# Expert weights in transfers of 2 MB, with 3 MB of them loaded ahead

### What does this kernel compute?

```python
def expert_choice_moe(h, w_router, b_router, w_gate_e, w_up_e, w_down_e):
    logits = jnp.einsum('bsd,de->bse', h, w_router) + b_router
    probs = jax.nn.softmax(logits, axis=-1)
    vals, idx = lax.top_k(jnp.swapaxes(probs, 1, 2), cap)          # cap = 32 tokens
    xe = jax.vmap(lambda hb, ib: hb[ib])(h, idx)
    a = jnp.einsum('becd,edf->becf', xe, w_gate_e)                 # 16 x 1024 x 2048
    u = jnp.einsum('becd,edf->becf', xe, w_up_e)                   # 16 x 1024 x 2048
    y = jnp.einsum('becf,efd->becd', jax.nn.silu(a) * u, w_down_e) # 16 x 2048 x 1024
    ...                                                            # scatter-add of y * vals
```

### What was edited?

There are 8 cells of 2 MB in place of 16 of 1 MB, with 16 KB in one run per partition and per row of the transfer. For gate and up weights a partition now holds two neighbouring rows of the matrix, so the features of `x` are taken in pairs in the transposes, in the gather and in the constants of the second norm; for the down weights a partition holds four rows. TensorE reports a cell as used once per 2 MB. Of the last expert's down weights, 2 MB go to `XB` and 1 MB to `late_down`, at the end of the first stage; both were idle during the experts. For that, some buffers of the first stage are laid together, the copy of `gate_f` moves ahead into the router's part, and in the first stage VectorE's `modulation(2)` and a half of `low("uf", 0)` move forward. The next block's first weights wait for the last use of their own ring slot, no longer for the end of all down products.

```diff
-NCELL = 16
+NCELL = 8
...
+    EARLY = 20
+    cell = [ring_cells[0], AC, A56, w_o_areas[0], ring_cells[1], w_o_areas[1], ring_cells[2], HT]
+    late_down = rows[:, row_at["gate_m"][0]:row_at["gate_m"][0] + 2048]
...
             if 0 <= n - plan.slab0["lru_x"] < NSLOT:
-                after = plan.done("experts_last", E_SIZE + L_DOWN)
+                used = {0: 16, 4: 12, 6: 22}[FROM_RING[n % NSLOT]]
+                after = plan.batch0["experts_last"] + cell_batch(L_CELLS, used)
...
+        def expert_cell(i, pair, half=False):
+            j, e = i % 12, 2 * pair + i // 12
+            if j < 8:
+                w = w_gate_e if j < 4 else w_up_e
+                src = w[bass.ds(e * D + (j % 4) * 256, 256), :]
             else:
-                src = w_down_e[bass.ds(e * DE + (j - 16) * 256, 256), :].rearrange("(p k) n -> p (k n)", p=P)
-                dst = cell[i % NCELL][:, :]
-            sp.dma_start(dst, src).then_inc(cell_loaded[i % NCELL], 16)
+                src = w_down_e[bass.ds(e * DE + (j - 8) * 512, 512), :]
+            src = src.rearrange("(p k) n -> p (k n)", p=P)
+            at = 2048 if half else 0
+            sp.dma_start(cell[i % NCELL][:, at:4096], src[:, at:4096]).then_inc(cell_loaded[i % NCELL], 16)
+
+        def early_cells():
+            src = w_down_e[NE * DE - DE:NE * DE - DE + 1024, :].rearrange("(c p k) n -> p c (k n)", c=2, p=P)
+            sp.wait_ge(products_done, plan.done("maskT", 0))
+            sp.dma_start(XB[:, :], src[:, 0, :]).then_inc(early_loaded[0], 16)
+            sp.wait_ge(S["gate_rows"], 2)
+            sp.dma_start(late_down, src[:, 1, 0:2048]).then_inc(early_loaded[1], 16)
...
+        early_cells()
-        for i in range(NCELL, 48):
+        for i in range(NCELL, 24):
             sp.wait_ge(products_done, cell_used(i, 0))
             expert_cell(i, 0)
...
+        def paired_chunk(a, c):
+            return a[:, P * (c - c % 2):P * (c - c % 2) + 2 * P].rearrange("p (f q) -> p q f", q=2)[:, c % 2, :]
...
-                for k in range(DC):
-                    w = cell_ready(pe, 24 * pos + 8 * part + k, pair)
-                    for j in range(4):
-                        last = mm(b[32 * j:32 * j + 32, :], xe_now[:, k, :], w[:, 512 * j:512 * j + 512],
+                for c in range(DC // 2):
+                    w = cell_ready(pe, 12 * pos + 4 * part + c, pair)
+                    for q in range(2):
+                        k = 2 * c + q
+                        for j in range(4):
+                            col0 = 2048 * q + 512 * j
+                            last = mm(b[32 * j:32 * j + 32, :], xe_now[:, k, :], w[:, col0:col0 + 512],
...
                     batch(last)
...
+        low("uf", 0, which=(0,))
         modulation(0)
         modulated_gain(g_mix, (0,), 8, "g_norm_mix")
-        low("uf", 0)
+        low("uf", 0, which=(1,))
...
+            if s == 7:
+                modulation(2)
             low(f"in{s + 1}", 0)
...
-            if s == 7:
-                modulation(2)
```

More of the change, by code:

```diff
@@ L109, in col, with paired @@
         return a.T
+    def paired(a):
+        return a.reshape(-1, P, 2).transpose(1, 0, 2).reshape(P, -1)
     parts = {"c": col(v("c"))}
@@ L115, in column_inputs @@
         parts[name] = col(v(name))
+    b_ada = v("b_ada").reshape(-1)
+    parts["b_ada"] = np.concatenate([col(b_ada[:3 * D]), paired(b_ada[3 * D:5 * D]), col(b_ada[5 * D:])], 1)
+    parts["g_norm_moe"] = paired(v("g_norm_moe"))
     return pack(parts)
@@ L238, in make_plan @@
     p.add("gather0", "WW")
-    cells = "A" * 7 + "W"
+    cells = "A" * 3 + "W"
     one = cells + cells + "W" + "WW" + "WW" + cells + "A"
@@ L336, in network @@
     x = sb("x", [P, TT, D])
-    xn = twinned("xn", [P, TT, D])
+    XA, A56 = twinned("XA", [P, 4096]), twinned("A56", [P, 4096])
+    xn = XA[:, 0:2048].rearrange("p (t d) -> p t d", t=TT)
+    twins["xn"] = twins["XA"][:, 0:2048].rearrange("p (t d) -> p t d", t=TT)
+    twins["A8"] = twins["XA"][:, 2048:4096]
+    twins["A5"], twins["A6"] = twins["A56"][:, 0:2048], twins["A56"][:, 2048:4096]
     HT = twinned("HT", [P, 4096])
@@ L340, in network @@
     AB, AC = twinned("AB", [P, 4096]), twinned("AC", [P, 4096])
-    A = [twinned(f"A{i}", [P, 2048]) for i in range(9) if i not in (1, 2, 7)]
-    A[1:1] = [AC[:, 0:2048], AC[:, 2048:4096]]
-    A.insert(7, HT[:, 0:2048])
+    A3, A4 = (twinned(f"A{i}", [P, 2048]) for i in (3, 4))
+    XB = twinned("XB", [P, 4096])
+    A0, mod_acc = XB[:, 0:2048], XB[:, 2048:4096]
+    twins["A0"] = twins["XB"][:, 0:2048]
+    A = [A0, AC[:, 0:2048], AC[:, 2048:4096], A3, A4, A56[:, 0:2048], A56[:, 2048:4096], HT[:, 0:2048],
+         XA[:, 2048:4096]]
     w_router = sb("w_router_sb", [P, DC, NE])
@@ L361, in network @@
     eps_col = sb("eps_col", [P, 1])
-    mod_acc = sb("tmp", [P, 2048])
     tmp = [mod_acc[:, 512 * i:512 * i + 512] for i in range(4)]
@@ L510, in network @@
     root = [xn_flat[:, 512 * i:512 * i + 512] for i in range(4)] + [tmp[2]]
[L511 to L516, removed]
+    w_o_areas = [AB if len(split_areas(f"w_o{h}", 0)) == 1 else XA for h in range(2)]
+    ring_cells = [ring[(plan.slab0[name] + s) % NSLOT] for name, s in (("conv_out", 1), ("w_o0", 0), ("w_o1", 0))]
+    FROM_RING = {(plan.slab0[name] + s) % NSLOT: i for name, s, i in (("conv_out", 1, 0), ("w_o0", 0, 4), ("w_o1", 0, 6))}
+    EARLY = 20
+    cell = [ring_cells[0], AC, A56, w_o_areas[0], ring_cells[1], w_o_areas[1], ring_cells[2], HT]
     assert len(cell) == NCELL
+    late_down = rows[:, row_at["gate_m"][0]:row_at["gate_m"][0] + 2048]
+    assert row_at["gate_f"][0] == row_at["gate_m"][0] + D
     def hidden_tiles(n):
@@ L579, in network @@
     cell_loaded = [sem(f"cell_loaded{i}") for i in range(NCELL)]
+    early_loaded = [sem(f"early_loaded{i}") for i in range(2)]
     mod_loaded = {i: sem(f"mod_loaded{i}") for i in sorted(set(MOD_CELLS))}
@@ L642, in network @@
              "zeroed", "sel_ready", "sel_prob_ready", "xe_ready", "w_scaled", "slots_ready", "e_y_ready", "rows_out", "bias_in",
-             "lam_exp_in", "lam_exp_out", "sp_ready", "ua_ready", "tanh_done", "decay_done", "mult_in",
+             "lam_exp_in", "lam_exp_out", "sp_ready", "gate_rows", "ua_ready", "tanh_done", "decay_done", "mult_in",
              "mult_out", "scan_done", "lru_ready", "qk_ready", "relu_used", "att_in", "att_exp",
@@ L666, in norm_no @@
         return k + 1 if k <= 2 else k
[L668 to L671, removed]
+    E_SIZE, E_GATE, E_UP, E_SCAT, E_GATHER, E_HT, E_DOWN, E_OUT = 18, 3, 7, 8, 9, 11, 16, 17
+    L_HT, L_DOWN, L_OUT = 9, 14, 15
+    E_CELLS = [list(range(8)) + list(range(13, 17))] * 2
+    L_CELLS = [E_CELLS[0], list(range(8)) + list(range(11, 15))]
     def split_norm(k):
@@ L677, in cell_batch, with cell_ready @@
     def cell_batch(where, i):
-        return E_SIZE * (i // 24) + where[i // 24][i % 24] + 1
-    def cell_ready(eng, i, pair):
+        return E_SIZE * (i // 12) + where[i // 12][i % 12] + 1
+    def cell_ready(eng, i, pair, m=0):
+        if m == 1 or m == 2:
+            eng.wait_ge(early_loaded[m - 1], 16)
+        if m == 1:
+            return XB
         eng.wait_ge(cell_loaded[i % NCELL], 48 * pair + 16 * (i // NCELL + 1))
@@ L771, in _ @@
         w_gate_e, w_up_e, w_down_e = dram("w_gate_e"), dram("w_up_e"), dram("w_down_e")
[L773 to L778, removed]
-                dst = cell[i % NCELL][:, :]
-            else:
-                src = w_down_e[bass.ds(e * DE + (j - 16) * 256, 256), :].rearrange("(p k) n -> p (k n)", p=P)
-                dst = cell[i % NCELL][:, :]
-            sp.dma_start(dst, src).then_inc(cell_loaded[i % NCELL], 16)
+        def expert_cell(i, pair, half=False):
[3 more added lines that the diff above has]
+                src = w[bass.ds(e * D + (j % 4) * 256, 256), :]
+            else:
+                src = w_down_e[bass.ds(e * DE + (j - 8) * 512, 512), :]
[8 more added lines that the diff above has]
+            sp.dma_start(late_down, src[:, 1, 0:2048]).then_inc(early_loaded[1], 16)
         def cell_used(i, pair):
@@ L788, in cell_used @@
                 return plan.batch0["experts"] + cell_batch(E_CELLS, i - NCELL) + pair * 2 * E_SIZE
[L789 to L794, removed]
+            return plan.batch0["experts"] + cell_batch(E_CELLS, i + 24 - NCELL) + (pair - 1) * 2 * E_SIZE
         load("conv_out", 1, two_halves(slot("conv_out", 1), k_rows(dram("w_conv_out"), 512, 512), 512))
@@ L797, in _ @@
         dense("w_o1", dram("w_o"), 1, 512)
[L798 to L801, removed]
+        for i in range(NCELL):
+            if i == 0:
                 sp.wait_ge(products_done, plan.done("conv_out", 3))
-            if i == 5:
+            if i == 1:
                 sp.wait_ge(S["z_ready"], 4)
-            if i in (7, 11):
-                sp.wait_ge(products_done, plan.done("w_o0" if i == 7 else "w_o1b", 0))
+            if i in (3, 5):
+                sp.wait_ge(products_done, plan.done("w_o0" if i == 3 else "w_o1b", 0))
```

(69 more changed lines are left out.)

### Where does the old version spend its time?

How to read it: one execution, slowest core, us unless ns; L and a number is a source line. 1 busy time by engine, 2 the same in 40 slices (tenths; PEclk the granted TensorE clock), 3 DMA queues, 4 the chain that set the end, 5 groups by cost and what they waited for, 6 DMA issues and landing times.

```text
span 2725.2 us, 35237 instructions
## 1 busy us (share of the span) xinstructions
PE 2389.8 (88%) x14411; PEld 1698.2 (62%) x14412; DVE 1341.1 (49%) x1880; ACT 787.0 (29%) x1102; POOL 22.7 (1%) x40
## 2 busy tenths in 40 slices
PE   5999777767777777779999999999999999999998
PEld 4998312112222222129889998888968888887887
DVE  5755100000000000016677776777687778777776
ACT  3332000000000000014444334434374334345432
POOL 1000000000000000000000000000000000000000
PEclk8999777777777777779999999999999999999999
DMA  9946899999999999995534555555414555552553
GB/s 386 344 172 266 339 421 422 422 422 422 421 422 422 422 422 422 421 379 202 188 128 155 185 185 171 185 185 201 141 47 155 186 179 201 190 174 80 181 191 118
DMA packets 246422, 720.21 MB, mean 264 GB/s; under 512 B 11256, under 2 KB 129032, under 8 KB 193712
## 3 DMA queue, kind: packets, MB, share of 16 engines
q1 hardware_dynamic: 244400, 708.88, 68.2%
q0 software_dynamic: 1920, 9.88, 0.9%
HBM read 717.65 MB, written 3.16 MB: 264 GB/s over the span
## 4 chain that ended last, share of the span: by engine, by line
PE 56%; DMA 22%; SPq 10%; issue 8%; DVE 3%; ACT 1%; POOL 0%; DVEq 0%; POOLq 0%; ACTq 0%
SPq L783 9%; PE bank L1392 9%; DMA A<-in_w_gate_e 7%; PE bank L922 6%; PE bank L923 6%; PE bank L924 6%; PE bank L1394 4%; PE bank_pair L922 4%; PE bank_pair L923 4%; PE bank_pair L924 4%; DMA ring<-in_w_gate_e 4%; DMA ring<-in_w_down_e 3%; DMA ring<-in_w_up_e 3%; PE bank L989 2%; DMA A<-in_w_up_e 2%
## 5 line engine op out<-in xcount | busy, mean ns | idle before, releaser
L1394 PEld LDWEIGHTS bank<-HT_r,ring_r 128*128 128x128 f32 x1408 | 264.8, 188 | 61.7
L2493 DVE TENSOR_TENSOR A<-bank,A 128x512 f32<-128x512 f32 x16 | 11.1, 691 | 587.0 <-PE bank L1173 587.0
L1394 PE MATMUL bank<-HT_r,ring_r 128*128 128x256 f32 x1408 | 277.0, 278 | 0.0
L924 PE MATMUL bank<-HT_r,ring_r 128*128 128x256 f32 x904 | 257.2, 285 | 0.0
L2214 DVE TENSOR_TENSOR ring_r<-ring,A_r 128x2048 fp32r<-128x2048 f32 (+1 forms) x93 | 201.0, 2194 | 27.6 <-ACT A_r L1740 27.5
L2214 DVE TENSOR_TENSOR ring_r<-ring,AB_r 128x2048 fp32r<-128x2048 f32 (+1 forms) x81 | 179.7, 2260 | 65.9 <-ACT AB_r L1740 65.9
L1392 PE MATMUL bank<-HT_r,AB_r 128*128 128x512 f32 x640 | 202.1, 397 | 2.3 <-DVE HT_r L2222 2.3
L1392 PE MATMUL bank<-HT_r,AC_r 128*128 128x512 f32 x640 | 201.2, 396 | 0.0
L1173 PE MATMUL bank<-ring,A 128*32 128x512 f32 x768 | 133.4, 780 | 75.4 <-DMA ring<-in_w_up_e 42.9
L2214 DVE TENSOR_TENSOR ring_r<-ring,AC_r 128x2048 fp32r<-128x2048 f32 x66 | 148.4, 2288 | 75.5 <-ACT AC_r L1740 75.4
L924 PE MATMUL bank_pair<-A_r 128*128 128x512 f32 x472 | 183.8, 389 | 0.0
(11 more groups left out here) (531 smaller groups left out, 4650.8 us busy)
## 6 DMA issues: line engine op xcount, KB each, us to landing
ring<-in_ffn_w_gu SPq DMA_DIRECT2D x88, 1024.0 KB, 7.0
ring<-in_w_gate_e SPq DMA_DIRECT2D x48, 1024.0 KB, 26.6
ring<-in_w_up_e SPq DMA_DIRECT2D x48, 1024.0 KB, 26.6
ring<-in_w_down_e SPq DMA_DIRECT2D x48, 1024.0 KB, 26.8
ring<-in_w_in SPq DMA_DIRECT2D x46, 1024.0 KB, 7.8
ring<-in_ffn_w_down SPq DMA_DIRECT2D x40, 1024.0 KB, 6.1
A<-in_w_gate_e SPq DMA_DIRECT2D x32, 1024.0 KB, 26.5
A<-in_w_up_e SPq DMA_DIRECT2D x32, 1024.0 KB, 26.9
```

What stands on the lines that cost most here:

```text
L924: return mm(out_, lhs[1], rhs[0], start=False, stop=stop, skip_group_check=True)
L1394: last = mm(both[:, 1, :], lows[k - k0], h_high[:, k, :], start=False, stop=(k == DC - 1), skip_group_check=True)
```

### What were the times without the change?

| | before |
|---|---|
| median of 3 runs | 2725.88 us (2725.37 to 2729.95) |
| the profiled execution's own time | 2727.01 us |
| its span in the trace | 2725.2 us |
| PE (TensorE matmul) busy | 2389.8 us (88%) |
| DVE (VectorE) busy | 1341.1 us (49%) |
| ACT (ScalarE) busy | 787.0 us (29%) |
| read from HBM | 717.65 MB |
| chain that ended last | PE 56%, DMA 22%, SPq 10%, issue 8%, DVE 3% |

### Faster or slower?

New time over old: 0.9891, so faster.

| | before | after |
|---|---|---|
| median of 4 runs | 2726.36 us (2725.37 to 2729.95) | 2697.05 us (2693.74 to 2698.13) |
| ratio, 95% interval | | 0.9891 [0.9879, 0.9903] |
| the profiled execution's own time | 2727.01 us | 2698.06 us |
| its span in the trace | 2725.2 us | 2696.3 us |
| PE busy | 2389.8 us | 2325.5 us |

The kernel is 29.3 us faster, 9 us more than forecast. The two profiled executions say where: 7.9 us before the first expert product, 21.5 us in the expert stage, and nothing behind it (0.5 us more).

What follows compares the result with a forecast made beforehand. The prediction took transfers to bound the kernel from 290 to 1207 us. Its terms, 18 + 7.5 - 4 = 21.5 us, were cut to 20 us less because the rate was least certain: 2706 us, range 2697 to 2718.

Steps and rivals of the forecast that it cites:

- higher transfer rate: Expert stage: half the packets load the same bytes 2% faster, saving 18 us over 910 us of loading.
- early loads: From 280 to 290 us, DMA engines nearly idle: 3 MB loaded there spare the expert stage 7.5 us.
- buffers of 2 MB: Expert stage: first refill some 2 us later, and 4 us of last products instead of 1.98; costs 4 us.
- moved VectorE work: Reordered VectorE work, put at nothing because TensorE has slack in the expert stage.
- losing case: Rate stays 422 GB/s, queue dry about 1 us per expert, first stage loses a few: 2733 us; chance of slower 0.04.
- the fit: Two loading stretches solved for about 16 ns per packet and 0.036 ns per byte; half the packets shrink loading 2.9%.

### Why was the prediction near in the expert stage and wrong in the sum?

The forecast was 2706 us (2697 to 2718), 20 us less than before: 18 us from a higher transfer rate, 7.5 us from the early loads, 4 us lost to buffers of 2 MB, and nothing from the moved VectorE work. Measured were 2697.05 us, 29.3 us less. The three terms of the expert stage sum to 21.5 us and 21.5 us were measured there; that they meet is luck, since the rate brought 4 us less than its term and the larger buffers cost 4 us less than theirs.

**The main cause.** Of the 29.4 us by which the next block's opening products came earlier in the profiled executions, 21.5 us arose in the expert stage (937.0 to 915.5 us), which is paced by its transfers, and 7.9 us before it. The largest single part is the length of the packets: with the same 2 MB transfers in runs of 8 KB, the rate fell from 428 back to 422 GB/s, the stage grew by 13.9 us and the kernel by 11.8. Without the early loads the stage grew by 6.8 us and the kernel by 4.5.

**The step that failed** is "The reordered VectorE work and the strided transposes I put at nothing, since TensorE has slack in the expert stage". The slack is that of the expert stage, but the moved work lies in the first stage, where TensorE was busy without a break up to the stop (16.00 us of the 16 from 140 to 156). There VectorE took its instructions in order: modulation(2), whose first instruction empties a bank (a part of the memory that TensorE writes its products to), stood behind two weight splits and 5.5 us of convolution work. TensorE had filled that bank by 153.9 us, as its timeline in the kernel before shows:

```profile
152.07 1.84 PE L1041 MATMUL bank<-ones,tmp 128*128 128x1 f32 x16
```

VectorE emptied it (the last line) at 165.0 us:

```profile
155.01 2.29 DVE L2214 TENSOR_TENSOR ring_r<-ring,xn_r 128x2048 fp32r<-128x2048 f32 x1 [2.33 <-ACT xn_r L1740]
157.22 2.28 DVE L2214 TENSOR_TENSOR ring_r<-ring,A_r 128x2048 fp32r<-128x2048 f32 x1
159.42 3.24 DVE L2348 SCALAR_TENSOR_TENSOR AC<-A,cols,AC 128x255 f32<-128x255 f32 x8
162.69 2.29 DVE L2351 TENSOR_TENSOR AC<-AC,A 128x2048 f32<-128x2048 f32 x1
165.02 0.17 DVE L2287 TENSOR_TENSOR small<-bank,cols 128x8 f32<-128x8 f32 x1
```

and the waits of TensorE in the same kernel, 140 to 260 us:

```profile
PE bank L922 <- DVE small L2287: 3.8, 1, 3.8
```

TensorE stood 3.8 us for an instruction of 0.17 us. From the last microsecond of the stop on the granted clock was at 1.2 GHz in place of 2.4, until 170.4 us: from 156 to 170 us it averages 0.78, which is some 6 us at half (14 us x 0.22 / 0.5). In the kernel after, the same instruction runs at 153.4 us:

```profile
153.43 0.17 DVE L2323 TENSOR_TENSOR small<-bank,cols 128x8 f32<-128x8 f32 x1 [1.43 <-PE bank L1074]
```

In this kernel TensorE is busy 14.00 of these 14 us at 1.00, and its lead over the kernel before grows from about 0.65 us at 153 us to 6.9 us at 243 us. The last microsecond of the 7.9 came behind that, in a second stretch where the clock drops. In its first 10 us it averages 0.66 in the two kernels with modulation(2) late and 0.83 or more in the six with it early, so this too seems to hang on the move; why was not tried. With modulation(2) alone put back the wait (3.7 us) returned and the kernel took 2703.97 us, 6.9 us more; with modulation(2) moved and nothing else, the kernel before took 2719.42 us, 6.0 us less. Since the transfers of the experts start from the end of the first stage, all of it reaches the end. The prediction had this move only on its losing side ("the reordered first stage loses a few more"). What TensorE waits for in the first stage, with these 3.8 us at one bank, had no place in the sum. The losing case itself, 2733 us, does not add up as stated: 2726 us less 7.5 us for the early loads and 16 us more for a queue that runs dry once per expert are 2734 us before the few for the first stage. The queue did not run dry (DMA share 1.01 in the changed kernel from 330 to 1130 us).

**The rate.** That it rises with the packets was right, its size too large: 2% taken, 2.9% by the fit, about 1.5% measured (422 to 428 GB/s), and 13.9 us in place of 18. The fit, from two stretches of the trace before, gave 16 ns per packet and 0.036 ns per byte. It counts the engines' time, and that did fall by 2.1% per byte: 101.2% of the engines' 120 us for 50.60 MB in runs of 8 KB, 100.6% for 51.40 MB in runs of 16 KB. But the shares are above 100%, so by this count packets overlap a little on an engine, and longer ones less (1.012 to 1.006); on that reading part of the cost per packet had been hidden already. The Trainium skill, page "HBM Reference", section "Specifications (TRN2)", puts a core that streams alone at about 425 GB/s, bounded by its DMA engines; the trace agrees, with 422 GB/s below that and 428 just above.

**The early loads** were sized about right: 7.5 us forecast, 6.8 us in the stage (4.5 us by the medians). With them the engines' idle time in the hole at the end of the first stage is two or three steps of 1 us in place of nine.

**The loss to 2 MB buffers** came to about nothing on balance: 4 us forecast, of which 2 us were for a later first refill and 2 us for the products behind the last transfer. The changed first stage with buffers and transfers of 2 MB, but with runs of 8 KB and no early loads, has a stage of 937.1 us, against 937.0 before and 936.3 with modulation(2) alone moved. Both losses are there, but smaller: the first refill starts about 1 us later behind the first product, and the last 2 MB leave 3.28 us of products, at a granted clock of 0.56, where the last 1 MB left 1.94 us. Most of that comes back behind them: from the end of these products to the 48 products that open the next block it takes 11.3 us in place of 13.1, at the full clock (1.00 from 1202 to 1222 us) where the kernel before had 0.66 (1209.7 to 1222.8 us). In the changed kernel even the last products run at full clock and take 1.92 us. The earlier release of the next block's ring slots, which the diff also has, was not undone alone, so its share in this is not shown.

**The earlier split of the first slab** accounts for about 2.6 of the 3.7 us by which the Fourier products came earlier, and nothing of it arrived: with it put back they began at 55.3 us in place of 52.7, and the kernel took 2697.30 us. (Kernels that do the same work up to there began them between 52.7 and 53.9 us.) The stretch from 60 to 100 us of the changed kernel has the DMA engines near full (shares 0.98 and 1.04 in its two halves), and the lead is down to 0.65 us by 153 us; that the loads take it is what these rows suggest, and no run tried it.

**What stays open.** In the kernels that have modulation(2) early, the first expert product starts between 275.3 and 278.1 us. The traces say where that arises: the two with 2 MB transfers in runs of 8 KB are 1.6 us ahead of the changed kernel at 150 us already, and the one with runs of 16 KB and no early loads gains 2.3 us between 242 and 264 us, where TensorE's clock averages 0.86 in place of 0.74, ahead of the early loads (the first is issued at 267.2 us). The kernel with modulation(2) put back was 1.75 us ahead at 150 us too, though its program is the changed one's up to there. So scatter is likely, but one profiled run of each does not prove it. The medians of the partial kernels carry it, which is why the stage's own lengths add up better than the medians.

### What carries over to other kernels?

When a change moves work on an engine that runs in order, list what the bottleneck engine waits for in that stage before pricing the move: a short instruction that empties a bank can stand behind a queue of work that nobody needs yet, and the stop then costs its own length and some half-clock time behind it (3.8 us became 6 to 7 by the medians). Where a stage is paced by its transfers, the time won before it and the bytes taken out of it add to what the rate gives. To price a longer packet, use the rate in GB/s of two kernels and not the engines' busy time per packet, which also holds what overlaps.

### What was not expected of the hardware?

With a queue that is always full, going from transfers of 1 MB to 2 MB did not matter, only the length of their runs: 1 MB and 2 MB transfers both ran at 422 GB/s with runs of 8 KB, and 2 MB transfers at 428 GB/s with runs of 16 KB. The Trainium skill, page "DMA: Bandwidth & Descriptors", section "Measured (HBM→SBUF, 128 partitions, SWDGE, issued from GpSimd)", gives its rates by transfer size and still sees more at 16 MB (425 GB/s) than at 1 MB (341 GB/s). It does not say how many were queued at once, and no run here shows a transfer alone.

Buffers of 2 MB changed the clock of a TensorE that waits for data about a third of the time: in the 800 us from 330 us on, the granted clock averaged 0.79 with 2 MB buffers, whether the runs were of 8 or 16 KB, and 0.74 with 1 MB buffers, with modulation(2) early or not; PE was busy 527 and 533 us in place of 571. In the stage that gave no time, since the transfers set the pace (937.1 us with 2 MB buffers and runs of 8 KB, 937.0 us before).
